# Hybrid decoder trunk, one core: first modulation from 16 separate early chunks, six of them multiplied on TensorE

## The chip, the cores and the metric

One Trainium2 chip, one core of it. The metric is the device time of one execution in microseconds. TensorE (PE), VectorE (DVE), ScalarE (ACT), GpSimd (POOL) and SyncE (SP, used only to issue DMAs) each run their own instruction stream and wait for one another on semaphores.

## What is computed

A two-layer decoder trunk over 256 tokens of width 1024, fp32. The part that matters here is the front of layer 0:

```
mod = silu(c) @ w + b                    # w: 1024 x 3072, c: one vector
shift, scale, gate = split(mod, 3)
h = rms(x, g) * (1 + scale) + shift
z = h @ w_cat                            # pool, conv, RWKV and gate columns
```

Then three token mixers work on columns of z (windowed pooling; a gated causal convolution of 31 taps with a layer norm; RWKV-7), their outputs are gated, summed, projected and added to x with `gate`. A SwiGLU block with its own modulation follows, and in layer 1 a mixture of experts in its place. There are four modulations in all, of the same size.

## The kernel before, in words

The whole trunk is one program; each engine's stream is written out by hand, and its order is the order of the code.

**A modulation.** The weight matrix of 1024 x 3072 is cut into 24 chunks of 128 rows by 1024 columns (512 KB): chunk n has row block k = n mod 8 and column third t = n div 8 (shift, scale, gate). One step on VectorE (`ada_steps`, line 965) multiplies a chunk by the per-partition scalar silu(c) of its row block and adds it to `ada_acc`, 3 x 1024 columns; the first of a third is a TENSOR_SCALAR (985), the others SCALAR_TENSOR_TENSOR (988). When a third is complete, `mod_columns` on PE (1641) sums over the partitions with 128x1 matmuls against ones, one for each 128 columns, into bank 7. `finish_mods` (999) adds the bias and forms the gain; `norm_scale` (1031) and ScalarE's `shifted` (673) then make h.

**Where chunks come from.** The first 12 chunks of layer 0 are loaded by SP in three DMAs of 2 MB (449 to 452) into `ring`, the buffer that also takes the projection weights ("fills"). So fills 0 to 2 of the projection wait until the chunks in their slot are used (`lead_used`, 459). All other chunks, 12 to 23 of this modulation and the 72 of the other three, come through `ada_ring`, three slots, requested by POOL (`ada_chunk`, 557), each when the chunk three before it has been used (`ada_free`).

**The start.** SP issues x, all constants (2504 columns), the lead chunks. PE waits for the constants and x, transposes x (line 2087), sums the squares (`mean_square`), sums 16 modulation columns (`mod_sums(0, 0)`) and begins the mixer. VectorE copies x, does two steps, the root of the norm (`norm_root`), 14 more steps (1418 to 1421), `finish_mods(0, 0)` and the mixer.

**The first blocks of the mixer.** PE makes blocks of 128 columns by 256 tokens, eight K steps each: six "pc" blocks (pooling and convolution inputs), 13 "z" blocks for RWKV, then the low-rank matmuls. Two PSUM banks (`take_za`) are emptied by ScalarE, for z into two `raw` buffers. VectorE does `conv_start` after the last pc block, then `mix_shift` (1049): each z block is mixed with its shifted self, and beside it come modulation steps (two in each of the first four blocks, then one; `ADA_Z`), and one tap of the convolution. The last eight of those 16 steps belong to the second modulation. Between z blocks 7 and 8 PE sums the gate columns of the first modulation. POOL issues chunks 16 to 23, then ten DMAs of small weights (`small_weights`), then four chunks of the second modulation, then does the pooling (583), and further chunks. The rest of the second modulation's steps stands later in the mixer (`BACK_ADA`).

Of the kernel before, what the change touches and what calls it, by code (L numbers as in the profile page):

```python
# [20 lines left out]
P = 128  # L21
# [3 lines left out]
KC = D // P  # L25
NT = SEQ // P
CONV_K = 31
NB_RKV = 12
# [14 lines left out]
TAPS = [(CONV_K - 1) * b // NB_RKV for b in range(NB_RKV + 1)]  # L43
ADA_Z = 1
TAPS0 = 1
# [4 lines left out]
MIX_FILLS = 16  # L50
ADA_LEAD = 12

# [23 lines left out]
P_C = DEPTH * P_W  # L76
# [39 lines left out]
def build_trunk(nc, x_in, consts, params, ada_w, w_in, pool_w, pool_proj, conv_proj, w0_row,  # L116
# [6 lines left out]
    with ctx:  # L123
# [3 lines left out]
        def sem(name):  # L127
            return ctx.enter_context(nc.semaphore(name))
# [181 lines left out]
        def block_of(t, hf):  # L310
# [3 lines left out]

        cst_in, par_in, x_in_tok, small_in = sem("cst_in"), sem("par_in"), sem("x_in_tok"), sem("small_in")
        ada_full = [sem(f"ada_full{i}") for i in range(3)]
        lead_full, lead_used = [sem(f"lead_full{i}") for i in range(ADA_LEAD // 4)], sem("lead_used")
        ada_free, mod_ps, mods_ready = sem("ada_free"), sem("mod_ps"), sem("mods_ready")
# [5 lines left out]
            sem(n) for n in ("x_ready", "xsq_ready", "ssum_ps", "hs_ready", "h_ready", "xt_ps"))  # L324
        c_sig_ready = sem("c_sig_ready")
        pooled, pool_ps, pool_y = sem("pooled"), sem("pool_ps"), sem("pool_y")
# [34 lines left out]

        def cols_of(l, c0, n):
# [80 lines left out]
        def _(sp):  # L445
            sp.dma_start(tokm, x_in.rearrange("(t p) d -> p t d", p=P)).then_inc(x_in_tok, 16)
            sp.dma_start(cst[:, :], consts).then_inc(cst_in, 16)

            for i in range(ADA_LEAD // 4):
                rows, c0 = 4 * P * (i % 2), 1024 * (i // 2)  # L450
                sp.dma_start(v3(ring, 4096 * i, 4, 1024), ada_w[0, 0, rows:rows + 4 * P, c0:c0 + 1024]
                             .rearrange("(k p) c -> p k c", p=P)).then_inc(lead_full[i], 16)

            def mixer_weights(l):
                for i in range(MIX_FILLS):
                    n = MIX_FILLS * l + i
                    s, dmas = FILLS[n]
                    if n < 3:
                        sp.wait_ge(lead_used, 4 * (n + 1))
                    if AFTER[n] is not None:  # L460
                        sp.wait_ge(*AFTER[n])
                    for off, src in dmas:
                        k, w = src.shape[1], src.shape[2]
                        sp.dma_start(fill_at(n, w, off, k), src).then_inc(ring_full[s], 16)

            def ffn_piece(at, slot, n, half):
# [77 lines left out]
        def _(pool):  # L544
# [83 lines left out]
            small_weights(0)  # L628
            pool.wait_ge(cst_in, 16)
            pool.wait_ge(pads_ready, 1)  # L630
            for n in range(4):
                ada_chunk(1, n)
            pooling(0)
            for n in range(4, KC + 3):
                ada_chunk(1, n)
# [14 lines left out]
        def _(act):  # L650
# [33 lines left out]
            def mixer(l):  # L684
                norm_in(2 * l)
                if l == 0:
                    act.wait_ge(pads_ready, 1)
                for b in range(2):
                    evac((l, "pc", b), pu3[:, b, PAD_P:])
# [250 lines left out]
        def _(dve):  # L940
            chain, zd, ada_n = [0], [0], [0]

# [22 lines left out]
            def ada_steps(count):  # L965

                for _ in range(count):
                    n = ada_n[0]
                    ada_n[0] += 1
                    li, t, k = n // 24, n // KC % 3, n % KC  # L970
                    acc = ada_acc[:, 1024 * t:1024 * (t + 1)]
                    lead = n < ADA_LEAD
                    if lead:
                        dve.wait_ge(lead_full[n // 4], 16)
                        chunk, used = ring[:, 1024 * n:1024 * (n + 1)], lead_used
                    else:
                        dve.wait_ge(ada_full[n % 3], 16 * ((n - ADA_LEAD) // 3 + 1))
                        chunk, used = ada_ring[:, n % 3, :], ada_free
                    if k == 0:
                        if li > 0:  # L980
                            if li == 2:
                                dve.wait_ge(za_ready, ZA[0, "mods", 0] + 1)
                            else:
                                dve.wait_ge(mod_ps, (1 if t < 2 else 2) if li == 1 else 3)
                        ins = dve.tensor_scalar(acc, chunk, c_silu[:, k:k + 1], None, ALU.mult)
                    else:
                        dve.wait_ge(*((lead_used, n) if n <= ADA_LEAD else (ada_free, 3 + n - ADA_LEAD)))
                        ins = dve.scalar_tensor_tensor(out=acc, in0=chunk, scalar=c_silu[:, k:k + 1],  # L988
                                                       in1=acc, op0=ALU.mult, op1=ALU.add)
                    ins.then_inc(used, 1)  # L990
# [58 lines left out]
            def mix_shift(l):  # L1049

                for b in range(NB_RKV + 1 + l):
# [10 lines left out]
                    if 4 <= b < 8:  # L1062
                        dve.tensor_scalar(kk_a[:, b - 4, :], dst, pcol(l, "kk_scale", b - 4), None, ALU.mult
                                          ).then_inc(kk_ready, 1)
                    if l == 0 and b < NB_RKV:
                        ada_steps(2 if b < 4 else ADA_Z)
                    if b < NB_RKV:
# [231 lines left out]
            def mixer(l):  # L1299
                norm_in(2 * l)  # L1300
                conv_start(l)
                mix_shift(l)
# [109 lines left out]
            dve.wait_ge(c_sig_ready, 1)  # L1412
            link(dve.tensor_tensor(c_silu[:, :], c_sig[:, :], par[:, P_C:P_C + KC], ALU.mult))
            for t in range(NT):
                dve.wait_ge(xt_ps, t + 1)
                src = ps_t[:, 1024 * t:1024 * (t + 1)].rearrange("p (k n) -> p k n", n=P)
                dve.tensor_copy(xT[:, :, P * t:P * t + P], src).then_inc(x_ready, KC // NT)
            ada_steps(2)
            norm_root(0)
            ada_steps(2 * KC - 2)  # L1420
            finish_mods(0, 0)
# [163 lines left out]
        def _(pe):  # L1585
# [62 lines left out]
            def mod_sums(li, part=None):  # L1648


                c0, c1 = ((0, 16), (16, 24), (0, 24))[2 if part is None else part]
                if part == 0:
                    pe.wait_ge(lead_used, ADA_LEAD)
                mod_columns(li, c0, c1, 7).then_inc(mod_ps, 1)

            def z_parts(w, c):
# [28 lines left out]
            def mixer(l):  # L1685
# [25 lines left out]
                for b in range(4 * l):  # L1711
                    c = slice(P * b, P * b + P)
                    pe.wait_ge(mix_done, ZMIX[l] + NB_RKV + 2)
                    give_za((l, "vres", b), [(w0_sb[VR, c], vres_in[VR, :])])
                pe.wait_ge(kksq_ready, l + 1)
                for b in range(4):
# [368 lines left out]
            for t in range(NT):  # L2085
                for k in range(KC):
                    last = pe.transpose(ps_t[:, 1024 * t + P * k:1024 * t + P * k + P], tokm[:, t, P * k:P * k + P], ident)
                last.then_inc(xt_ps, 1)
            mean_square(0)
            mod_sums(0, 0)  # L2090
            mixer(0)


# [150 lines left out]
```

## Time and profile before

| | us |
|---|---|
| median of 3 runs | 2038.41 (2037.23 to 2041.44) |
| profiled execution | 2044.73 |
| its span | 2042.9 |
| PE busy in the span | 1871.6 (92%) |
| DVE busy | 1458.5 (71%) |
| ACT busy | 956.2 (47%) |
| POOL busy | 103.7 (5%) |

Times inside the span count from its start. The 1.8 us between span and execution lie around it. A PE that is busy is not PE at its peak: two records stand for one fp32 matmul (two passes), and the granted clock is a column of its own. On every row the part in brackets is the idle time of that engine just before, with what ended it.

### The profile page before, as it was taken

The numbers are of one execution on the slowest core, as the hardware profiler recorded it, in microseconds if no ns is written. First come the engines' busy times: TensorE is split into PE (matmuls) and PEld (weight loads), VectorE is DVE, ScalarE is ACT, GpSimd is POOL, SyncE is SP. The second block draws the span as 40 slices with busy tenths as digits, with TensorE's granted clock in tenths as the row PEclk, the third lists the DMA queues.
The fourth block names the chain that finished last, engine by engine and source line by source line (L and its number), as shares of the span: only waits on it lengthen the run. The fifth ranks groups of instructions, "written<-read, shape, count | busy, mean of one in ns | idle before, by whom it ended". The sixth has DMA issues, their size and how long they took to land.

```text
span 2042.9 us, 29280 instructions
## 1 busy us (share of the span) xinstructions
PE 1871.6 (92%) x11534; PEld 1558.4 (76%) x11534; DVE 1458.5 (71%) x1417; ACT 956.2 (47%) x812; POOL 103.7 (5%) x151
## 2 busy tenths in 40 slices
PE   2978989879998989899599999999999999999995
PEld 2857878758887868788488888888888888888884
DVE  5376654665542855533689998999989999889994
ACT  0112121044432131210377776777767777677772
POOL 0130110200002002100000000000000000000000
PEclk7888988889998979989699999999999999999997
DMA  9461341785523514512499998999989999899990
GB/s 347 152 237 43 116 176 47 270 276 185 185 89 116 173 66 169 185 43 82 150 346 367 358 375 315 355 362 371 370 301 363 368 371 370 304 357 371 371 357 21
DMA packets 220521, 504.57 MB, mean 247 GB/s; under 512 B 9808, under 2 KB 36560, under 8 KB 220320
## 3 DMA queue, kind: packets, MB, share of 16 engines
q1 hardware_dynamic: 207680, 458.56, 61.6%
q0 software_dynamic: 12768, 44.96, 6.4%
q8 instruction: 56, 0.92, 0.2%
q14 instruction: 17, 0.14, 0.0%
HBM read 502.43 MB, written 1.05 MB: 246 GB/s over the span
## 4 chain that ended last, share of the span: by engine, by line
PE 78%; DVE 12%; DMA 4%; issue 3%; ACT 2%; DVEq 0%; POOL 0%; SPq 0%; ACTq 0%; POOLq 0%
PE ps L1589 23%; PE ps L1968 17%; PE ps L1970 17%; PE ps L1969 17%; DMA wide<-in_ada_w 4%; DVE wide L988 2%; DVE conv_y L1122 2%; DVE w_lo L1325 2%; PE ps L1984 1%; PE ps L2147 1%; DVE scr L963 1%; DVE rkv L1059 1%; ACT w_hi L813 1%; DVE tmp L1058 1%; DMA cst<-in_consts 0%
## 5 line engine op out<-in xcount | busy, mean ns | idle before, releaser
L1325 DVE TENSOR_TENSOR w_lo<-ring,w_hi 128x2048 fp32r<-128x2048 f32 x369 | 840.2, 2291 | 144.9 <-ACT w_hi L813 144.8
L813 ACT ACTIVATE w_hi<-ring 128x2048 fp32r<-128x2048 f32 x369 | 707.7, 1919 | 323.0 <-PE ps L1970 319.1
L1968 PE MATMUL ps<-w_hi,f_hi 128*128 128x512 f32 x1072 | 426.5, 398 | 9.2 <-DVE f_lo L1426 7.5
L1970 PE MATMUL ps<-w_hi,f_lo 128*128 128x512 f32 x1072 | 419.6, 391 | 0.0
L1969 PE MATMUL ps<-w_lo,f_hi 128*128 128x512 f32 x1072 | 419.2, 391 | 0.0
L1589 PE MATMUL ps<-h,ring 128*128 128x256 f32 x1392 | 322.5, 391 | 10.6 <-ACT h L677 5.6
L1589 PEld LDWEIGHTS ps<-h,ring 128*128 128x128 f32 x1392 | 267.7, 194 | 53.7 <-issue 8.7
L1968 PEld LDWEIGHTS ps<-w_hi,f_hi 128*128 128x128 f32 x1072 | 202.3, 189 | 51.5 <-issue 9.3
L1970 PEld LDWEIGHTS ps<-w_hi,f_lo 128*128 128x128 f32 x1072 | 202.2, 189 | 44.0
L1969 PEld LDWEIGHTS ps<-w_lo,f_hi 128*128 128x128 f32 x1072 | 202.6, 189 | 40.5
L1968 PE MATMUL ps<-w_hi,act_hi 128*128 128x512 f32 x536 | 213.7, 399 | 8.8 <-DVE act_lo L1341 8.0
L1969 PE MATMUL ps<-w_lo,act_hi 128*128 128x512 f32 x536 | 211.8, 395 | 0.0
L1970 PE MATMUL ps<-w_hi,act_lo 128*128 128x512 f32 x536 | 210.7, 393 | 0.0
L988 DVE SCALAR_TENSOR_TENSOR wide<-wide,c_silu 128x1024 f32<-128x1024 f32 x74 | 95.9, 1296 | 58.3 <-DMA wide<-in_ada_w 54.3
L1968 PEld LDWEIGHTS ps<-w_hi,act_hi 128*128 128x128 f32 x536 | 100.5, 187 | 34.0 <-DVE act_lo L1341 8.9
L1970 PEld LDWEIGHTS ps<-w_hi,act_lo 128*128 128x128 f32 x536 | 100.8, 188 | 24.3
L1969 PEld LDWEIGHTS ps<-w_lo,act_hi 128*128 128x128 f32 x536 | 101.0, 188 | 22.4
L658 ACT ACTIVATE sg<-ps 128x256 f32<-128x256 f32 x32 | 12.3, 384 | 170.9 <-PE ps L1589 170.9
L1589 PEld LDWEIGHTS ps<-scr 64*64 64x64 f32 x2752 | 79.6, 137 | 11.2 <-issue 10.2
L1589 PE MATMUL ps<-scr 64*64 64x64 f32 x2752 | 83.9, 222 | 2.0 <-issue 1.6
L671 ACT ACTIVATE h<-x 128x2048 f32<-128x2048 f32 x5 | 9.5, 1909 | 122.6 <-DVEq L1319 99.2
L1122 DVE SCALAR_TENSOR_TENSOR conv_y<-conv_a,par,conv_y 128x256 f32<-128x256 f32 x120 | 62.8, 525 | 3.5
(278 smaller groups left out, 1581.4 us busy)
## 6 DMA issues: line engine op xcount, KB each, us to landing
ring<-in_moe_w SPq DMA_DIRECT2D x336, 1024.0 KB, 7.1
wide<-in_ada_w POOLq DMA_DIRECT2D x84, 512.0 KB, 4.9
ring<-in_w_in SPq DMA_DIRECT2D x20, 2048.0 KB, 8.9
ring<-in_ffn_w SPq DMA_DIRECT2D x66, 512.0 KB, 4.5
ring<-in_w_o SPq DMA_DIRECT2D x4, 2048.0 KB, 11.3
ring<-in_ada_w SPq DMA_DIRECT2D x3, 2048.0 KB, 21.2
ring<-in_rwkv_proj SPq DMA_DIRECT2D x2, 2048.0 KB, 7.8
ring<-in_w_in SPq DMA_DIRECT2D x2, 1024.0 KB, 7.9
```

The source lines that it names most:

```text
L813: act.activation(w_hi[:, slot % N_SPLIT, :], pieces[:, slot, :], ACT.Identity).then_inc(hi_ready, 1)
L963: dve.reciprocal(a, a).then_inc(inv_in, 1)
L988: ins = dve.scalar_tensor_tensor(out=acc, in0=chunk, scalar=c_silu[:, k:k + 1], in1=acc, op0=ALU.mult, op1=ALU.add)
L1058: link(dve.tensor_tensor(tmp[rows, :], z[:, 0:SEQ], z[:, 1:SEQ + 1], ALU.subtract))
L1059: dve.scalar_tensor_tensor(out=dst, in0=tmp[rows, :], scalar=mu, in1=z[:, 1:SEQ + 1], op0=ALU.mult, op1=ALU.add).then_inc(mix_done, 1)
L1122: ins = dve.scalar_tensor_tensor(out=cy[:, b, :], in0=ca[:, b, j:j + SEQ], scalar=pcol(l, "conv_w", b * CONV_K + j), in1=cy[:, b, :], op0= ...
L1325: dve.tensor_tensor(w_lo[:, slot % N_SPLIT, :], pieces[:, slot, :], w_hi[:, slot % N_SPLIT, :].bitcast(f32), ALU.subtract).then_inc(split_ ...
L1589: return pe.matmul(dst, lhs, rhs, start=start, stop=stop, **kw)
L1968: pe.matmul(dst, lh, rh, start=first, stop=False, skip_group_check=True)
L1969: pe.matmul(dst, lh, rl, start=False, stop=False, skip_group_check=True)
L1970: return pe.matmul(dst, ll, rh, start=False, stop=last, skip_group_check=True)
L1984: last = pe.transpose(ps_t[:, 1024 * t + P * j:1024 * t + P * j + P], act_sb[:, t, P * j:P * j + P], ident)
```

## The change

The first 16 chunks, the shift and scale thirds, are all requested by SP at the start, in nine DMAs, into buffers that are first needed later (`scr`, `rkv_t`, `merged_t`), so that `ring` is free for the projection's fills at once. Chunks 0 to 5 are multiplied on PE (`lead_rows`): silu(c) of the row block is a weight operand of one column, the chunk streams past it in two halves of 512, and the row of 1024 sums collects in banks 5 and 6; ScalarE copies that row to `v_first[0:1]`. VectorE does steps 6 to 15 alone, so it has 10 in place of 16 before the first projection. `lead_sums` on PE adds, for each of the first eight columns, the row (one-partition weight operand) and VectorE's partial sum, and takes the other eight from VectorE alone. Of the constants only the first 256 columns (identity and ones) are loaded at the start, the others behind fill 1. Modulation steps move: 12 (chunks 16 to 27) stand right after the first norm, ahead of `conv_start`, and 4 beside z blocks 0, 2, 4 and 9. POOL requests seven chunks of the second modulation before it starts the pooling, in place of four.

```
-ADA_Z = 1
+ADA_PC, ADA_Z = 12, (0, 2, 4, 9)
...
-ADA_LEAD = 12
+ADA_LEAD, LEAD_PE = 16, 6
+LEAD_DMAS = ((0, 2), (2, 2), (4, 2), (6, 2), (8, 2), (10, 2), (12, 2), (14, 1), (15, 1))
...
+        def lead_at(n, count=1):
+            tile, first = (scr, n) if n < 12 else (rkv_t, n - 12) if n < 15 else (merged_t, 0)
+            return tile[:, 1024 * first:1024 * (first + count)]
+        def lead_landed(n):
+            i = max(i for i, (first, _) in enumerate(LEAD_DMAS) if first <= n)
+            return lead_full[i], 16
...
-            sp.dma_start(cst[:, :], consts).then_inc(cst_in, 16)
-            for i in range(ADA_LEAD // 4):
-                rows, c0 = 4 * P * (i % 2), 1024 * (i // 2)
-                sp.dma_start(v3(ring, 4096 * i, 4, 1024), ada_w[0, 0, rows:rows + 4 * P, c0:c0 + 1024]
-                             .rearrange("(k p) c -> p k c", p=P)).then_inc(lead_full[i], 16)
+            sp.dma_start(cst[:, 0:C_BONES], consts[:, 0:C_BONES]).then_inc(cst_in, 16)
+            for i, (n, count) in enumerate(LEAD_DMAS):
+                rows, c0 = P * (n % KC), 1024 * (n // KC)
+                sp.dma_start(lead_at(n, count).rearrange("p (k c) -> p k c", c=1024),
+                             ada_w[0, 0, rows:rows + count * P, c0:c0 + 1024].rearrange("(k p) c -> p k c", p=P)
+                             ).then_inc(lead_full[i], 16)
...
-                    if n < 3:
-                        sp.wait_ge(lead_used, 4 * (n + 1))
...
+                    if n == 1:
+                        sp.dma_start(cst[:, C_BONES:], consts[:, C_BONES:]).then_inc(cst_more, 16)
...
             small_weights(0)
-            pool.wait_ge(cst_in, 16)
             pool.wait_ge(pads_ready, 1)
-            for n in range(4):
+            for n in range(ADA_PC - KC + 3):
                 ada_chunk(1, n)
+            pool.wait_ge(cst_more, 16)
             pooling(0)
-            for n in range(4, KC + 3):
+            for n in range(ADA_PC - KC + 3, KC + 3):
                 ada_chunk(1, n)
...
-                norm_in(2 * l)
                 if l == 0:
+                    square_x(0)
+                    root(rstd[:, :])
+                    act.wait_ge(mod_row_ps, 1)
+                    act.activation(v_first[0:1, :], ps_t[0:1, 5 * 512:7 * 512], ACT.Identity).then_inc(mod_row, 1)
+                    shifted(0, hT, h_ready)
                     act.wait_ge(pads_ready, 1)
+                else:
+                    norm_in(2 * l)
...
-            chain, zd, ada_n = [0], [0], [0]
+            chain, zd, ada_n = [0], [0], [LEAD_PE]
...
-                    if k == 0:
+                    if k == 0 or n == LEAD_PE:
...
-                    if l == 0 and b < NB_RKV:
-                        ada_steps(2 if b < 4 else ADA_Z)
+                    if l == 0 and b in ADA_Z:
+                        ada_steps(1)
...
                 norm_in(2 * l)
+                if l == 0:
+                    ada_steps(ADA_PC)
                 conv_start(l)
...
-            ada_steps(2)
+            ada_steps(KC - LEAD_PE + 1)
             norm_root(0)
-            ada_steps(2 * KC - 2)
+            ada_steps(KC - 1)
             finish_mods(0, 0)
...
+            def lead_rows(first, last):
+                for n in range(first, last):
+                    pe.wait_ge(*lead_landed(n))
+                    for h in range(2):
+                        ins = mm(bank(5 + h, 512, 0, 1), c_silu[:, n:n + 1], lead_at(n)[:, 512 * h:512 * h + 512],
+                                 n == 0, n == LEAD_PE - 1)
+                return ins
+            def lead_sums():
+                pe.wait_ge(mod_row, 1)
+                pe.wait_ge(lead_used, KC - LEAD_PE)
+                for c in range(KC):
+                    mm(bank(7, 24)[:, c:c + 1], v_first[0:1, P * c:P * c + P], cc(C_ONES, 1, 0, 1), True, False)
+                    mm(bank(7, 24)[:, c:c + 1], ada_acc[:, P * c:P * c + P], cc(C_ONES, 1), False, True)
+                pe.wait_ge(lead_used, ADA_LEAD - LEAD_PE)
+                for c in range(KC, 2 * KC):
+                    last = mm(bank(7, 24)[:, c:c + 1], ada_acc[:, P * c:P * c + P], cc(C_ONES, 1))
+                last.then_inc(mod_ps, 1)
...
+                pe.wait_ge(cst_more, 16)
                 pe.wait_ge(kksq_ready, l + 1)
...
+            pe.wait_ge(c_silu_ready, 1)
+            lead_rows(0, 2)
             mean_square(0)
-            mod_sums(0, 0)
+            lead_rows(2, LEAD_PE).then_inc(mod_row_ps, 1)
+            lead_sums()
             mixer(0)
```

## Rows read from the trace of the kernel before

**Rows 1.** Chain that ended last, in order of time: start us, us, what.

```profile
39.52 6.86 DMA wide<-in_ada_w
...
47.84 6.97 PE ps L1589 x32
56.41 27.25 PE ps L1589 x112
...
139.69 7.17 PE ps L1589 x10
```

**Rows 2.** Timeline, layer 0: last pc evacuation, first and last mixing of a z block.

```profile
80.23 0.38 ACT L658 ACTIVATE conv_b_<-ps 128x256 f32<-128x256 f32 x1 [3.07 <-PE ps L1589]
...
84.17 0.42 DVE L1058 TENSOR_TENSOR tmp<-raw 128x256 f32<-128x256 f32 x1 [1.93 <-ACT raw L658]
...
138.17 0.48 DVE L1059 SCALAR_TENSOR_TENSOR lora_in<-tmp,par,raw 128x256 f32<-128x256 f32 x1
```

**Rows 3.** Groups by line, VectorE, 84 to 139 us, forms kept apart.

```profile
L988 DVE SCALAR_TENSOR_TENSOR wide<-wide,c_silu 128x1024 f32<-128x1024 f32 x14 | 19.0, 1360 | 2.8 <-DMA wide<-in_ada_w 2.2
```

**Rows 4.** Windows: us, then PE, PEld, DVE, ACT, POOL busy, PEclk, DMA share, GB/s.

```profile
50.00:55.00 5.00, 4.79 (x23) 4.70 (x23) 0.17 (x1) 0.00 (x0) 0.00 (x0) 0.50 0.19 77
...
60.00:65.00 5.00, 5.00 (x20) 4.22 (x19) 0.00 (x0) 0.38 (x1) 0.00 (x0) 0.79 0.01 3
...
145.00:150.00 5.00, 3.39 (x8) 1.43 (x5) 0.00 (x0) 2.15 (x4) 0.00 (x0) 0.50 0.00 0
```

**Rows 5.** DMA issues and rates (40 slices of 1.5 us), 0 to 60 us.

```profile
GB/s 0 117 401 432 461 390 418 407 401 418 407 410 407 410 418 404 407 415 199 264 404 399 360 311 350 23 273 393 404 416 408 403 178 281 27 0 0 0 0 0
...
ring<-in_ada_w SPq DMA_DIRECT2D x3, 2048.0 KB, 21.2
...
wide<-in_ada_w POOLq DMA_DIRECT2D x7, 512.0 KB, 7.2
cst<-in_consts SPq DMA_DIRECT2D x1, 1252.0 KB, 8.6
gate_r<-in_x SPq DMA_DIRECT2D x1, 1024.0 KB, 5.0
```

**Rows 6.** Timeline of the start, PE and VectorE.

```profile
9.89 3.68 PE L2087 MATMUL ps<-cst,gate_r 128*128 128x128 f32 x16 [9.89 <-DMA cst<-in_consts]
...
16.89 5.82 PE L1589 MATMUL ps<-h,cst 128*128 128x256 f32 x16 [3.33 <-ACT h L671]
18.25 0.75 DVE L985 TENSOR_SCALAR wide<-ring,c_silu 128x1024 f32<-128x1024 f32 x1 [3.36 <-DMA ring<-in_ada_w]
...
23.21 1.75 DVE L963 RECIPROCAL rstd<-rstd 128x256 f32<-128x256 f32 x1
24.88 8.13 DVE L988 SCALAR_TENSOR_TENSOR wide<-ring,c_silu,wide 128x1024 f32<-128x1024 f32 x6
...
55.24 3.26 DVE L1035 SCALAR_TENSOR_TENSOR h<-x,gain,rstd 128x256 f32<-128x256 f32 x8
```

**Rows 7.** Timeline, layer 1, projection and low-rank matmuls.

```profile
640.68 71.94 PE L1589 MATMUL ps<-h,ring 128*128 128x256 f32 x320 [3.98 <-ACT h L677]
...
709.16 0.39 ACT L658 ACTIVATE raw<-ps 128x256 f32<-128x256 f32 x1 [3.07 <-PE ps L1589]
...
714.40 1.09 PE L1589 MATMUL ps<-w_sb,cst 1*128 1x512 f32 x2 [1.78 <-ACT lora_in L703]
...
718.56 1.02 ACT L705 ACTIVATE scr<-ps 128x1024 f32<-128x1024 f32 x1 [4.30 <-PE ps L1589]
```

**Rows 8.** Timeline, sums of the eight gate columns in layer 0.

```profile
107.66 1.84 PE L1589 MATMUL ps<-cst,wide 128*128 128x1 f32 x16
```

**Rows 9.** Line 561 (POOL requests of modulation chunks), 0 to 300 us.

```profile
DMA to landing us min/median/max: 3.7/5.1/13.8
```

**Rows 10.** Timeline, POOL, first small weight to next chunk request.

```profile
95.94 0.52 POOL L570 DMA_DIRECT2D lora_w<-in_w  x1
...
101.43 1.09 POOL L561 DMA_DIRECT2D wide<-in_ada_w  x2
```

More of the change, by code:

```diff
@@ L312, in block_of @@
             return t[:, :, P * hf:P * hf + P]
-        cst_in, par_in, x_in_tok, small_in = sem("cst_in"), sem("par_in"), sem("x_in_tok"), sem("small_in")
+        cst_in, cst_more, par_in, x_in_tok, small_in = sem("cst_in"), sem("cst_more"), sem("par_in"), sem("x_in_tok"), sem("small_in")
         ada_full = [sem(f"ada_full{i}") for i in range(3)]
-        lead_full, lead_used = [sem(f"lead_full{i}") for i in range(ADA_LEAD // 4)], sem("lead_used")
+        lead_full, lead_used = [sem(f"lead_full{i}") for i in range(len(LEAD_DMAS))], sem("lead_used")
+        mod_row_ps, mod_row = sem("mod_row_ps"), sem("mod_row")
         ada_free, mod_ps, mods_ready = sem("ada_free"), sem("mod_ps"), sem("mods_ready")
@@ L324, in build_trunk @@
             sem(n) for n in ("x_ready", "xsq_ready", "ssum_ps", "hs_ready", "h_ready", "xt_ps"))
-        c_sig_ready = sem("c_sig_ready")
+        c_sig_ready, c_silu_ready = sem("c_sig_ready"), sem("c_silu_ready")
         pooled, pool_ps, pool_y = sem("pooled"), sem("pool_ps"), sem("pool_y")
@@ L973, in ada_steps @@
                     if lead:
-                        dve.wait_ge(lead_full[n // 4], 16)
-                        chunk, used = ring[:, 1024 * n:1024 * (n + 1)], lead_used
+                        dve.wait_ge(*lead_landed(n))
+                        chunk, used = lead_at(n), lead_used
                     else:
@@ L986, in ada_steps @@
                     else:
-                        dve.wait_ge(*((lead_used, n) if n <= ADA_LEAD else (ada_free, 3 + n - ADA_LEAD)))
+                        dve.wait_ge(*((lead_used, n - LEAD_PE) if lead else (ada_free, 3 + n - ADA_LEAD)))
                         ins = dve.scalar_tensor_tensor(out=acc, in0=chunk, scalar=c_silu[:, k:k + 1],
@@ L1412, in _ @@
             dve.wait_ge(c_sig_ready, 1)
-            link(dve.tensor_tensor(c_silu[:, :], c_sig[:, :], par[:, P_C:P_C + KC], ALU.mult))
+            dve.tensor_tensor(c_silu[:, :], c_sig[:, :], par[:, P_C:P_C + KC], ALU.mult).then_inc(c_silu_ready, 1)
+            dve.wait_ge(c_silu_ready, 1)
             for t in range(NT):
@@ L1648, in mod_sums @@
             def mod_sums(li, part=None):
-                c0, c1 = ((0, 16), (16, 24), (0, 24))[2 if part is None else part]
-                if part == 0:
-                    pe.wait_ge(lead_used, ADA_LEAD)
+                c0, c1 = (16, 24) if part == 1 else (0, 24)
                 mod_columns(li, c0, c1, 7).then_inc(mod_ps, 1)
+            def lead_rows(first, last):
[15 more added lines that the diff above has]
+                last.then_inc(mod_ps, 1)
             def z_parts(w, c):
```

## The prediction

> **What bounds the kernel now.** I read the page first, for the profiled execution's own time (2044.73 us; its span is 2042.9) and the busy shares, then the chain of waits in order of time, because a change at the front of a kernel is worth what it takes off that chain. Up to 140 us two pieces of the chain belong to the first modulation. The sixteenth weight chunk is requested only at 39.52, when a slot of the three-slot ring on POOL's queue comes free, and lands 6.86 us later; one VectorE step and 32 matmul records of column sums follow, and the first projection matmul starts at 56.41 [rows 1]. The second is less visible: the chain leaves PE during the 13 z blocks and comes back to it at 139.69, the low-rank matmuls [rows 1]. In between it runs over VectorE: the first z block is mixed at 84.17 and the thirteenth is done at 138.65 [rows 2], 54.5 us of nearly gapless work, of which 16 are modulation steps (14 of them take 1360 ns on average) [rows 3].
>
> The clock of TensorE has to be read beside it: 0.50, that is 1.2 GHz, through the column sums (50 to 55), risen on average to 0.79 in 60 to 65, and 0.50 again at 145 to 150 after the wait for VectorE [rows 4].
>
> Everything from 139.69 on follows in a chain to the end and every DMA there is released by work of the chain, so a shift there is a shift of the end. I look for it nowhere else.
>
> **The change part by part.**
>
> Landing. All 16 chunks now stand in SP's queue behind x and 256 columns of constants (0.13 MB instead of 1.28). In the trace 6.19 MB (x, constants, 368 columns of parameters, three POOL chunks, the first four lead chunks) are there at 18.25, when the first step starts, and the row of rates shows about 405 GB/s from 3 us on [rows 5, 6]; (18.25 - 2.9) us x 0.405 MB/us = 6.2 MB, so the queue is in order and POOL's 1.76 MB are all ahead. In the same way the new order gives: chunks 6 and 7 (7.13 MB) at 20.5, 8 and 9 at 23.1, chunk 15 (11.33 MB) at 30.9, the first projection fill (13.43 MB) at 36.1. The fills no longer wait for VectorE. Nine SP issues instead of three: the three lead landings took a median of 21.2 us [rows 5], far longer than an issue, so they cost nothing as long as the queue is never empty.
>
> The Trainium skill, "DMA: Bandwidth & Descriptors", Specifications, gives about 358 GB/s as a core's limit at HBM, which speaks against asking for everything at once: by it chunk 15 would come at 34.5 and chunks 6 and 7 at 22.8, and the sum below would be 2 us worse. The rows show 400 and more for most of the first 27 us, so I keep 405.
>
> TensorE's lead. Transposes need x (5.0 us after its issue [rows 5], so 5.7) and now only the small constants: they start at about 6.3 instead of 9.89 [rows 6] and end at 10.0. Each chunk then costs two 512-column matmuls of two passes each. A pass of a 512-column fp32 moving operand takes 0.855 us at 1.2 GHz (eight such passes fill the 7.17 us of 139.69) and 0.43 at 2.4 (x2 in 1.09, overlapped ends, in layer 1) [rows 1, 7]. No row shows a weight operand of one column, so whether these raise the clock is open. The nearest rows, the low-rank and the column-sum matmuls, ran 7 us each without leaving 0.50, whereas the 128x256 sums of squares that start at 16.89 take 5.82 us, which is about seven passes at the slow and nine at the fast level [rows 1, 6, 7]. I take: chunks 0 and 1 slow (8 x 0.855 = 6.8, to 16.8), sum of squares 5.8 (to 22.6), chunks 2 to 5 fast (16 x 0.43 = 6.9, to 29.5). Bounds: all fast, 24.8; all slow, 36.3. ScalarE's copy of the row is about 1.1 us (1.02 for 1024 columns [rows 7]). Then 32 records of sums for the first eight columns, at the slow price (6.97 / 32 = 0.218 each [rows 1]) 7.0 us, to 37.8.
>
> VectorE's lead has 10 steps instead of 16. Steps 6 (0.75) and 7 (1.37) end at 22.7, step 8 lands 23.1 and ends 23.9; the root of the norm (2.25, from the end of the sums of squares at 22.71 to that of the reciprocal at 24.96 [rows 6]) to 26.2; seven steps at 1.37 to 1.39 (six in 8.13 [rows 6]) to 36.0. So here it is VectorE, not the landing at 30.9, that ends last, and TensorE's first sums (37.8) end a little later still.
>
> Second eight columns: 16 records, slow 3.5 us, fast 1.84 [rows 1, 8]. Before, all 16 columns (32 records, 6.97) came after the last step. I take slow, the level of the sums of before: 41.3. From the end of the sums to the first projection matmul it took 1.6 us (54.81 to 56.41 [rows 1]); so it starts at 42.9, after the fill's landing at 36.1. **Gain at the front: 56.41 - 42.9 = 13.5 us.** The clock ramp at the start of the projection is left as it was.
>
> The 12 steps put ahead of the convolution. VectorE is free 2.1 us after the first projection matmul (58.50 against 56.41 [rows 1, 6]), at 45.0, and was idle until the pc blocks ended; TensorE needs 23.8 us for those (56.41 to the last evacuation at 80.23 [rows 1, 2]). Three chunks are in the ring; each other one is requested when the chunk three before it is done. The first step ends at 45.8. A landing takes L = 5.1 (median; 3.7 to 13.8 [rows 9]). POOL's queue also has the small weights between chunks 23 and 24, 5.5 us of issues [rows 10], which now stand in the way of chunk 24. Chain: chunk 16 done, L, 19, 20, 21 done, ten small issues, L, 24 done, L, 27 done; 58.9 + 3L = 74.2 us. pc ends at 66.7, so the convolution starts 7 us late and the first mix at 76.6, some 6 us behind.
>
> z blocks. VectorE's work there was 54.5; 12 steps (12 x 1.30; the mean of 1360 ns holds three slowed beside POOL's pooling) and a DMA wait of 2.2 go [rows 3]: 36.7, and it ends at 113.3. POOL's pooling, and with it the slowing of VectorE by POOL, only moves to the first z blocks; it stays in the 36.7. TensorE now sets the end: in layer 1, where nothing holds it, the last z block is evacuated 68.5 us after the first projection matmul (640.68 to 709.16 [rows 7]); with 1.9 for the eight mod columns [rows 8] that is 113.3, 2.4 for evacuation, mixing and two activations gives 115.7, and I add 1.1 us (an estimate) because two PSUM banks and two buffers take up most but not all of the 6 us lag: 116.8 instead of 139.69, **22.9 us earlier, 9.4 of it from here.**
>
> The low-rank matmuls. TensorE now waits about 2.5 us for them, not 9.7. Layer 1 shows the case: from 714.40 the sigmoid starts after 4.16 us [rows 7], where layer 0 takes 7.17 [rows 1]. **3.0 us more**; bound, nothing. After that both layers show the same low clock, so nothing further.
>
> Edits without a price: the constants' remainder goes behind two fills in SP's queue (1.15 MB, 3 us; POOL needs it 30 us later, PE later still); the three chunk tiles lie in buffers first written in the z blocks or later; ScalarE's row copy stands ahead of the shift, which waits for VectorE anyway. If that cover went, each would cost its own 1 to 3 us.
>
> Sum: 13.5 + 9.4 + 3.0 = 25.9, say 26 us. Against the profiled 2044.73 it gives 2018.7. The median of the runs shown, 2038.41, is 6.3 below the profiled execution, and I take the 26 off it: 2012.4.
>
> **The rivals.**
> - Slow rows: the clock does not rise for any row matmul of chunks 2 to 5 (36.3), sums to 44.5, second sums to 48.0, projection at 49.6. Gain 19: 2019. For it: the two narrow stretches at 0.50 [rows 1, 4]; against: the sums of squares stand right before. 0.12.
> - Fast rows: the row matmuls raise the clock themselves; VectorE's 36.0 ends last, projection at 41.3, the lag a little smaller relative to it. Gain 28: 2010. 0.12.
> - Later landings: the queue with nine small requests gives 358 instead of 405 GB/s; the whole VectorE lead moves by 2 to 4 us: 2015. The page cited above states that figure. The rows are against it. 0.08.
> - Late ring: L is 7.7 instead of 5.1, the 12 steps end 7.8 us later, nearly all of it reaches TensorE: 2019. 0.06.
> - Slower than before: the same chain with a larger L. VectorE's z work is then the bound, and the end of mixing is back at 138.65 when the first mix starts at 102.0, the steps end at 99.6, so 58.9 + 3L = 99.6 and L = 13.6. At L = 15.1 it is 4.5 us slower, 2043. The 13.8 in [rows 9] shows such a landing, but it is the longest of all, and once the first three fills are in, SP asks for no other until the fourth pc block is done. 0.03.
> - No net effect (the time goes into a wait I do not see): 0.03, 2038.
>
> **How the numbers follow.** The forecast has 0.56, 2012.4, with its own range of 2008 to 2017. The range reaches to fast rows plus a clock that is still up at the projection (3 us more, less the spread of the runs) on one side, 2004, and to the slow rows and late ring together on the other, 2024; some 0.1 to 0.15 is left out. A measurement of this kernel can tell about 0.2%, 4 us: only the last two cases are not faster. Faster 0.94, same 0.03, slower 0.03.
>
> **What would show it.** In the changed profile: the first projection matmul at 41 to 44 (49 or more: slow rows); VectorE's seven lead steps without DMA waits between them; the last of the 12 steps at 70 to 76 with three waits for the ring; PE nearly gapless from there to about 114; low-rank matmuls at about 117 and taking 4.2 us. The prediction is wrong if PE waits for VectorE in the z blocks for more than 4 us in all, or if the time saved by 120 us is not there at the end.

## The result, and the profile after

The changed kernel takes 2030.99 us (median of 20 runs, 2027.35 to 2036.49) against 2040.26 for the kernel before in the same runs: ratio 0.9958, 95% interval 0.995 to 0.9967. It is faster by about 9 us, a third of the 26 forecast, and lies outside the forecast's range. The profiled execution took 2029.06 us, its span is 2027.1.

To see where the time came from and where it went, follow one event after another in three profiled executions: the two of the kernel before show how far one kernel scatters, 5.5 us by layer 1 and 7 at the end (start times in us, from the timelines; the second execution is the run b2 below).

| event | before | before, second execution | changed | changed less second |
|---|---|---|---|---|
| first projection matmul | 56.41 | 56.29 | 41.11 | -15.2 |
| low-rank matmuls, layer 0 | 139.69 | 139.63 | 120.49 | -19.1 |
| reciprocal behind them | 160.47 | 160.40 | 140.55 | -19.9 |
| pooling matmuls, layer 0 | 183.92 | 183.85 | 164.00 | -19.9 |
| first `pool_a` matmul (first p gate), layer 0 | 193.66 | 193.31 | 177.31 | -16.0 |
| pooling matmuls, layer 1 | 760.57 | 755.08 | 739.25 | -15.8 |
| the same `pool_a` matmul, layer 1 | 768.36 | 762.86 | 753.66 | -9.2 |
| end of the span | 2042.9 | 2035.9 | 2027.1 | -8.8 |

19.9 us are won by 164 us. Then 3.9 and 6.6 are lost again, in the same stage of each layer. That stage, from the pooling matmuls to the first `pool_a` matmul (called "the stage" from here on), holds the pooling matmuls, three sets of 64x64 products and the projection of the first p gate. It took 9.74 and 7.79 us before (9.46 and 7.78 in the second execution) and takes 13.31 and 14.41 now, though the change edits nothing in it.

The timeline of the changed kernel shows the start, on PE and VectorE (compare [rows 6]):

```profile
6.62 3.67 PE L2129 MATMUL ps<-cst,gate_r 128*128 128x128 f32 x16 [6.62 <-DMA cst<-in_consts]
...
11.67 5.43 PE L1611 MATMUL ps<-scr,c_silu 128*1 128x512 f32 x8 [1.38 <-DMA scr<-in_ada_w]
...
17.03 3.72 PE L1611 MATMUL ps<-h,cst 128*128 128x256 f32 x16
20.68 7.03 PE L1611 MATMUL ps<-scr,c_silu 128*1 128x512 f32 x16
23.55 0.75 DVE L1004 TENSOR_SCALAR wide<-scr,c_silu 128x1024 f32<-128x1024 f32 x1 [0.40 <-DMA scr<-in_ada_w]
34.58 1.28 DVE L1007 SCALAR_TENSOR_TENSOR wide<-merged,c_silu,wide 128x1024 f32<-128x1024 f32 x1
35.91 3.58 PE L1611 MATMUL ps<-cst,wide 128*128 128x1 f32 x16 [1.25 <-DVE wide L1007]
41.11 1.19 PE L1611 MATMUL ps<-h,ring 128*128 128x256 f32 x2 [1.62 <-ACT h L690]
```

Read it as a race of two lists. TensorE has the row done at 27.71 and its first sums by 34.7; VectorE's last lead step ends at 35.86, and the second sums start 0.05 us later. VectorE ends last.

The chain that ended last, in order of time (start us, us, what; compare [rows 1]):

```profile
44.15 5.93 DMA wide<-in_ada_w
...
53.60 0.51 POOL lora_w L583
...
59.08 8.37 DMA wide<-in_ada_w
67.47 0.76 DVE wide L1004
68.24 0.28 issue
68.52 7.12 DMA wide<-in_ada_w
...
82.64 5.38 PE ps L1611 x16
...
120.49 6.46 PE ps L1611 x10
...
167.14 0.69 PE ps L1611 x32
167.83 3.61 issue
```

Three landings of ring chunks, 5.9 to 8.4 us each, are on the chain, with the small weights' issues between the first and the second. The last line is new: 3.61 us in which PE waits for nothing that the profile shows. The timeline of PE has it, with its twin in layer 1:

```profile
167.14 0.69 PE L1611 MATMUL ps<-scr,rkv 64*64 64x64 f32 x32 [0.19 <-ACT pool_a L749]
171.45 0.69 PE L1611 MATMUL ps<-scr,rkv 64*64 64x64 f32 x32 [3.61 <-issue]
172.07 5.41 PE L1611 MATMUL ps<-h,ring 128*128 128x256 f32 x16
...
742.38 1.02 PE L1611 MATMUL ps<-scr,rkv 64*64 64x64 f32 x51 [0.19 <-ACT pool_a L749]
746.99 0.69 PE L1611 MATMUL ps<-scr,rkv 64*64 64x64 f32 x13 [3.59 <-issue]
747.62 6.20 PE L1611 MATMUL ps<-h,ring 128*128 128x256 f32 x16
```

And the kernel before, in the same place of layer 0, with the gates of layer 1 as the last line:

```profile
187.05 1.16 PE L1589 MATMUL ps<-scr,rkv 64*64 64x64 f32 x64 [0.19 <-ACT pool_a L730]
188.14 1.99 PE L1589 MATMUL ps<-h,ring 128*128 128x256 f32 x8
191.82 1.99 PE L1589 MATMUL ps<-h,ring 128*128 128x256 f32 x8 [1.69 <-issue]
...
764.80 3.72 PE L1589 MATMUL ps<-h,ring 128*128 128x256 f32 x16
```

Call the place of the stall the cut. In layer 0 it lies 40 MATMUL records earlier in the changed kernel: 32 of the 64 products, and 8 gate records. Exactly 40 MATMUL and 40 LDWEIGHTS records have been added ahead of it: 12 row matmuls and 8 more column sums, two passes each. So the cut seems to stay at one place in TensorE's code, counted in instructions, with the added code pushing the products across it (tested below). The windows (us, then PE, PEld, DVE, ACT, POOL busy, PEclk, DMA share, GB/s) show the second half of the bill: the granted clock is below 1.00 behind each stall, and 16 gate records take 5.41 and 6.20 us where 3.72 is the price without one.

```profile
20.00:27.00 7.00, 7.00 (x19) 1.58 (x18) 5.45 (x6) 0.42 (x1) 0.00 (x0) 1.00 1.03 410
...
60.00:70.00 10.00, 10.00 (x49) 8.79 (x48) 1.52 (x2) 1.16 (x3) 1.26 (x3) 1.00 1.04 373
...
120.00:125.00 5.00, 4.51 (x10) 2.40 (x11) 0.00 (x0) 0.34 (x1) 0.00 (x0) 0.62 1.04 404
...
172.00:178.00 6.00, 6.00 (x32) 4.94 (x22) 1.50 (x3) 0.00 (x0) 0.00 (x0) 0.72 0.02 5
...
748.00:754.00 6.00, 6.00 (x18) 4.86 (x18) 1.02 (x2) 0.00 (x0) 0.00 (x0) 0.61 0.01 3
```

What is loaded there? The profile's page lists a DMA queue "q8 instruction" with 57 packets and 0.93 MB in the whole span, 16.3 KB each. In the DMA view of 168 to 169 us one of them stands among 199 packets of a 2 MB projection fill, which SP issued at 164.10, as the r gates (the 64 records ahead of the pooling matmuls) end:

```profile
q1 hardware_dynamic: 199, 0.41, 104.5%
q8 instruction: 1, 0.02, 6.0%
```

The theory: TensorE's code comes in blocks of 16 KB, and a block that is asked for while a fill keeps all DMA engines busy comes late. The Trainium skill, "Advanced Engine Details and Errata", ISA Cache, says that an engine's instruction cache has lines of 16 KB or 256 instructions; the packets' size here agrees. The rival: position costs nothing and the gain is lost to something else of the change, such as the new DMAs.

### The profile page after: what moved, and what is told of

Same layout as the page of the kernel before. It is cut to its first block, busy times and chain, and to the rows that moved or that the text cites. A ratio compares the mean times of both kernels' runs of the same rounds, so it can differ in the third digit from the quotient of the medians.

```text
span 2027.1 us, 29354 instructions
## 1 busy us (share of the span) xinstructions
PE 1882.9 (93%) x11574; PEld 1561.0 (77%) x11574; DVE 1450.3 (72%) x1411; ACT 956.9 (47%) x813; POOL 100.7 (5%) x147
## 4 chain that ended last, share of the span: by engine, by line
PE 78%; DVE 11%; DMA 5%; issue 3%; ACT 2%; POOL 0%; DVEq 0%; SPq 0%; ACTq 0%; POOLq 0%
PE ps L1611 23%; PE ps L2010 17%; PE ps L2012 17%; PE ps L2011 17%; DMA wide<-in_ada_w 4%; DVE w_lo L1346 2%; DVE wide L1007 2%; DVE conv_y L1141 1%; PE ps L2026 1%; DMA scr<-in_ada_w 1%; PE ps L2192 1%; DVE scr L982 1%; ACT w_hi L832 1%; DVE h L1054 1%; DVE rstd L982 0%
## 5 line engine op out<-in xcount | busy, mean ns | idle before, releaser
L1007 DVE SCALAR_TENSOR_TENSOR wide<-wide,c_silu 128x1024 f32<-128x1024 f32 x70 | 90.1, 1287 | 64.5 <-DMA wide<-in_ada_w 61.1
```

## The experiments

Each ratio is to the kernel before, timed on the same chip.

**Repeats.** The changed kernel once more, and one execution of the kernel before (the column "second execution" above).

> The changed kernel once more, for a second profile. Theory A (part of the gain is given back later, at places where PE waits for nothing that the profile shows and then runs at the lower clock): ratio 0.995 to 0.997; the low-rank matmuls of layer 0 again start 18 to 20 us earlier than before, and between them and the end 4 to 10 us of that are lost again, with the two 3.6 us stalls at the same matmuls (layer 0 and layer 1, after the 64x64 products). Rival (the loss behind the front is the scatter of one profile): the stalls stand elsewhere or nowhere, and the lead at the low-rank matmuls is kept to the end.

> The kernel before once more, for a second profile: the scatter of its stages. Theory A: stages before 290 us agree within 1 us with the first profile, and the unexplained PE stalls stand at the same matmuls. Rival: they move from run to run.

Measured: 2029.59 us, 0.9951 (0.9933 to 0.9968); one run of the kernel before at 2037.73. The two stages take 13.14 and 14.05 us again, and 9.46 and 7.78 in the kernel before. The loss belongs to the kernel, not to one execution.

**One half of the change each.** `front_only` keeps the new start and puts the 16 steps beside the z blocks as before; `steps_only` keeps the start of before and moves the steps.

```
front_only (against the changed kernel):
-            for n in range(ADA_PC - KC + 3):
+            for n in range(4):
...
-                    if l == 0 and b in ADA_Z:
-                        ada_steps(1)
+                    if l == 0 and b < NB_RKV:
+                        ada_steps(2 if b < 4 else 1)
...
-                if l == 0:
-                    ada_steps(ADA_PC)
steps_only: the reverse of these lines, in the kernel before
```

> The changed start, with the 16 steps back beside the z blocks as before. If front and step move add up as in the profile of the changed kernel (15.3 at the first projection matmul, 3.9 in the z blocks): first projection matmul at 41, low-rank matmuls at about 124 to 125, 4 us slower than the changed kernel. Rival (the 12 steps ahead of the convolution cost as much as they bring, since their ring meets the fills): low-rank matmuls at 120 to 122, time as the changed kernel.

> The start of before, with 12 of the 16 steps ahead of the convolution. First projection matmul at 56. If the ring's landings of 8 to 11 us were due to the fills that SP asks for while the pc blocks run: the same collision here, low-rank matmuls at 135 to 136, 4 us before those of before. If the collision comes only with the earlier fills of the new start: landings of 5, low-rank matmuls at 130 to 132, 8 to 10 us earlier than before.

Measured: `front_only` 2036.19 us, 0.9983 (0.9971 to 0.9994); `steps_only` 2031.92, 0.9963 (0.995 to 0.9976). The half with the larger gain at its own place gave less at the end. `front_only` is 15.6 us ahead at the low-rank matmuls (124.0), and its two stages take 12.87 and 14.20 us. `steps_only`, with TensorE's code as it was, is only 6.3 ahead there (133.38), between the two cases that I had named, but its stages take 9.60 and 7.78. The loss goes with the new start, which brings the added TensorE code, and not with the moved steps. `front_only` is 6.6 us slower than the changed kernel, where I expected 4. The steps also gain more with the old start (6.3 us) than with the new one (3.5, from 124.0 to 120.49): the three landings on the chain of `steps_only` take 5.09, 6.38 and 6.84 us.

**Code alone.** `before_pad80` adds nothing but 80 semaphore increments at the head of TensorE's stream to the kernel before; `after_pad96` and `after_pad176` add increments to the changed kernel (96 at the head; 120 there and 56 before the second column sums).

```
+            for _ in range(80):
+                pe.sem_inc(pe_pad, 1)
             pe.wait_ge(cst_in, 16)
```

> The kernel before with 80 semaphore increments put at the head of PE's stream, where PE waits some 9 us for its first data: as many instructions as the change adds to PE there (12 row matmuls and 8 row sums, each two passes of a weight load and a matmul). Nothing else changes. Theory A (the stalls come where the end of a block of PE's code falls into the 64x64 products): the 3.6 us stalls of the changed kernel appear at the same matmuls in both layers, and the kernel is 8 to 11 us slower than before. Rival (the stalls belong to the changed data flow, such as the fills that come earlier): ratio 0.999 to 1.001.

> The changed kernel with 96 increments at the head of PE's stream. Theory A: the block ends move again, by 96 of 256 instructions, to the 64x64 products before the present place in layer 0 and to the start of the third products in layer 1; the stalls move with them, by that many instructions. Whether they are shorter is open: 0.990 to 0.998. Rival: no stall moves, ratio as the changed kernel.

> The changed kernel with 176 semaphore increments in PE's stream (120 at its head, 56 ahead of the wait for the last modulation steps), so that with the 80 of the change the code behind them lies 256 instructions later than before. Theory A with blocks of 256 instructions (16384 bytes each by the DMA records): the stalls stand as in the kernel before (1.7 us at the gate matmuls of layer 0, none in layer 1), and the kernel is 8 to 10 us faster than the changed kernel, ratio to before 0.990 to 0.992; 1 or 2 us less if the increments reach into the path. Rival: ratio 0.995 to 0.997 as the changed kernel.

Measured: `before_pad80` 2053.67 us, 1.0069 (1.0054 to 1.0084). The increments are not free: the transposes begin at 13.14 in place of 9.89 and the first projection matmul at 59.08. At the low-rank matmuls this delay is 2.4 us (142.08). The two stages take 12.97 and 13.50 us, 9 more than in the kernel before; some 2.5 of the 14 us are in neither. The stalls stand at the same products as in the changed kernel, within one record (timeline of PE):

```profile
189.37 0.73 PE L1590 MATMUL ps<-scr,rkv 64*64 64x64 f32 x33 [0.19 <-ACT pool_a L731]
193.42 1.07 PE L1590 MATMUL ps<-scr,rkv 64*64 64x64 f32 x31 [3.32 <-issue]
...
764.83 1.03 PE L1590 MATMUL ps<-scr,rkv 64*64 64x64 f32 x52 [0.19 <-ACT pool_a L731]
769.58 0.45 PE L1590 MATMUL ps<-scr,rkv 64*64 64x64 f32 x12 [3.71 <-issue]
769.96 5.41 PE L1590 MATMUL ps<-h,ring 128*128 128x256 f32 x16
```

`after_pad96` takes 2017.86 us, 0.9898 (0.988 to 0.9916): 12 us faster than the changed kernel by adding instructions, although they delay its first projection matmul by 6 us, to 46.88. Both stages take 7.78. I had expected the stalls to move with the block ends; instead neither stage has one (timeline of PE, layer 0):

```profile
172.12 1.16 PE L1612 MATMUL ps<-scr,rkv 64*64 64x64 f32 x64 [0.19 <-ACT pool_a L750]
```

The two stages give 12.2 us and the delay takes 5.0 of them at the pooling matmuls (168.99 against 164.00); some 5 of the 12 us are in no row that I read. `after_pad176` adds 176 to the 80 of the change, 256 in all, and the cut comes back to the gates of layer 0, within one record of its place in the kernel before:

```profile
181.76 1.78 PE L1612 MATMUL ps<-h,ring 128*128 128x256 f32 x7
185.37 2.21 PE L1612 MATMUL ps<-h,ring 128*128 128x256 f32 x9 [1.83 <-issue]
```

Its stages take 9.88 and 7.78, as before. Its time misses what I expected, 2034.3, 0.9969 (0.9955 to 0.9983) in place of 0.990 to 0.992, as its increments lie on the path (first projection matmul at 54.76, 13.7 us later than in the changed kernel). Eighty instructions at the head are enough for both stalls, without any other part of the change; the rival is out.

**Small weights later.** In the changed kernel the ten small-weight requests of POOL move behind the pooling.

```
-            small_weights(0)
             pool.wait_ge(pads_ready, 1)
...
             pooling(0)
+            small_weights(0)
```

> The changed kernel with the ten small weights requested by POOL behind the pooling in place of ahead of chunk 24. If the 12 steps are late because their last chunks are requested behind those ten and then meet the fills of the pc blocks: chunks 24 to 27 land 4 to 6 us sooner, the convolution starts at 70 to 72 instead of 76.9, the 4.3 us wait of PE in the z blocks goes, low-rank matmuls 4 to 6 us earlier, ratio to before 0.9925 to 0.994. Rival (it is the bandwidth that the fills take, whoever asks first): convolution at 75 to 77, ratio as the changed kernel.

Measured: 2025.81 us, 0.9933 (0.9916 to 0.995), some 4 us faster than the changed kernel. The convolution starts at 71.18 in place of 76.87 and the low-rank matmuls at 114.80 in place of 120.49. The landings stay slow (the DMA share in 60 to 70 is 1.03), but chunk 24 is no longer requested behind ten others. The chain has the landings without the issues between them:

```profile
43.91 6.16 DMA wide<-in_ada_w
...
53.06 5.18 DMA wide<-in_ada_w
...
60.62 9.33 DMA wide<-in_ada_w
```

They take 20.7 us together, against 21.4 in the changed kernel; what left the chain is the 5.5 us of the ten issues (53.60 to 59.08 there). PE's wait in the z blocks falls from 4.3 to 1.7 us, where I had expected it to go.

**The fill later.** This separates "a code block costs 3.6 us wherever it is met" from "it is held up by the fill". No TensorE instruction is added; SP's fill waits until the third products are done. `late_both` joins it with the edit above, and `before_late_fill` makes it in the kernel before.

```
                     if AFTER[n] is not None:
                         sp.wait_ge(*AFTER[n])
+                    if i == 9:
+                        sp.wait_ge(amat_ps, 3 * (l + 1))
```

> The changed kernel, in which the 2 MB fill that SP issues as the first four r gates end (at 164.10 in layer 0) waits until TensorE has made the third 64x64 products, in both layers; no TensorE instruction is added, so the block of TensorE's code ends at the same matmul as in the changed kernel. Theory that the stall there is a code load held up by that fill's packets: the stalls of 3.61 and 3.59 us fall to 1.7 us or less (what the stall at 191.82 of the kernel before took), the 16 gate matmuls behind them go from 5.4 and 6.2 us back towards 3.7, the stage from the pooling matmuls to pool_a takes some 10 to 11 us in place of 13.3 and 14.4, and the time is near 2022 us (ratio to the kernel before 0.990 to 0.992). Rival, that a code block costs its 3.6 us wherever it is met, whatever else moves: the stalls stay, the ratio stays at 0.995 to 0.996. Rival, that the fill is needed sooner than I think: PE waits for the ring's landing at the gates behind it and the time is 2030 us or more.

> Both single edits on the changed kernel: the ten small weights requested behind the pooling, and the 2 MB fill behind the third 64x64 products; no instruction of TensorE added. If the two losses are separate, their gains add: 4 us from the small weights (2025.81 against 2029.59 for the changed kernel), and 7 to 8 us from the fill if a code load held up by it is what stalls TensorE: near 2018 us, ratio 0.989. If the code block costs the same wherever it is met: 2026 us, ratio 0.993.

> The kernel before, with the same edit as in the run above it: the 2 MB fill waits for the third 64x64 products in both layers. Theory that the delay pays only where a block of TensorE's code is loaded beside that fill at those products: here the block ends among the first gate matmuls in layer 0 (1.69 us at 191.82) and nowhere near in layer 1, so at most 1.7 us plus the clock is to be won and the fill, now issued near 188.2 in place of 184.02, still covers that point; the stages stay at 9.7 (8 to 12) and 7.8 us and the ratio is within 0.998 to 1.002. If the delay itself is what pays (the rows of the ring, the DMA engines left to others), the ratio is 0.995, as 10 us were won by it in the changed kernel.

Measured: `late_fill` 2019.46 us, 0.9901 (0.9884 to 0.9918); `late_both` 2015.13, 0.9885 (0.9866 to 0.9904). In the timeline of `late_fill` the cut is at the same records, but costs next to nothing, and the gates run at the full price:

```profile
165.56 0.69 PE L1613 MATMUL ps<-scr,rkv 64*64 64x64 f32 x32 [0.19 <-ACT pool_a L751]
166.74 0.69 PE L1613 MATMUL ps<-scr,rkv 64*64 64x64 f32 x32 [0.49 <-issue]
167.37 3.72 PE L1613 MATMUL ps<-h,ring 128*128 128x256 f32 x16
...
738.33 1.02 PE L1613 MATMUL ps<-scr,rkv 64*64 64x64 f32 x51 [0.19 <-ACT pool_a L751]
740.21 0.45 PE L1613 MATMUL ps<-scr,rkv 64*64 64x64 f32 x13 [0.86 <-issue]
740.59 3.72 PE L1613 MATMUL ps<-h,ring 128*128 128x256 f32 x16
```

The same packet is there, now ahead of the cut and alone (DMA view of 164 to 165 us of `late_fill`):

```profile
DMA packets 1, 0.02 MB, mean 16 GB/s; under 512 B 0, under 2 KB 0, under 8 KB 0
q8 instruction: 1, 0.02, 5.5%
```

So in the changed kernel the code block came behind packets of the fill. The packet records give its times: it ends at 169.87 and 745.56 in the changed kernel, at 190.31 in the kernel before, and at 165.18 and 738.81 in `late_fill`, and each time TensorE goes on 1.4 to 1.6 us later. That ties the stall to this packet, with the fill beside it or without. The stages take 8.50 and 8.96 us, better than expected, and the two edits of `late_both` add up, 4 and 10 us. `before_late_fill` is a half miss: I expected the fill to still cover the cut in layer 0, but the 1.69 us stall went (stage 7.78 in place of 9.74), so there too it was the fill. In time nothing is seen: 2036.97, 0.9997 (0.9982 to 1.0011), an interval from 3.7 us faster to 2.2 slower, which would hide the 1.7. The 10 us are not won by the delay as such; they come where it uncovers a code load.

**Both losses mended, with the position moved off the path.** The small weights later, and 96 increments in four groups of 24 ahead of waits of layer 0 that TensorE sits out.

```
+                for _ in range(24 * (l == 0)):
+                    pe.sem_inc(pe_pad, 1)
                 pe.wait_ge(lora_ready, 2 * (l + 1))
...
(likewise ahead of the waits for cst_more, sigt_ready and rkk_ready)
```

> The changed kernel with the small weights requested behind the pooling, and with 96 semaphore increments on TensorE set in four groups of 24 ahead of waits of layer 0 that it sits out anyway (2.56 us before the low-rank products, 1.61, 1.51 and 2.09 us behind them). If the loss in the pooling stage is one of code position, the end of the code block leaves the third products in both layers as it did with 96 increments at the head of TensorE's stream (stage 7.78 us in both), without the 6 us that those cost at the front: 2025.8 less 10 to 12, so 2014 to 2016 us, ratio 0.987 to 0.989, if the increments lie inside the waits; each group that does not fit costs up to 2.4 us. If the padding at the head helped by its delay of the front and not by the position, the time stays near 2026 us or is slower.

Measured: 2010.53 us, 0.9861 (0.9843 to 0.9879), the fastest of all: 28 us under the kernel before. Stages 7.78 and 7.79. Some of the increments do not fit their waits (the gates behind start 2 us later than in `late_small`, 144.74 against 142.71), and the time still is better than expected: 15 us under `late_small`, where the two stages give 10.6 (they took 13.04 and 13.15 there). The other 5 or more are in no row that I read.

## Why the prediction was wrong, step by step

- **The front, forecast 13.5 us, measured 15.2.** Chunk 8 was forecast at 23.1 and its step started at 23.55, straight from its landing; the window 20 to 27 shows 410 GB/s. By the figure of the Trainium skill that the prediction cited ("DMA: Bandwidth & Descriptors", Specifications, about 358 GB/s), its 8.18 MB would have come at 25.7, an estimate; the trace does not agree. By that estimate VectorE's lead would have ended near 38.5, so the forecast's sum would have been under 1 us worse and not 2, as the prediction says. VectorE's last step was forecast to end at 36.0 and ended at 35.86. TensorE was faster than the sum had it: chunks 2 to 5 took 7.03 us, the fast price as assumed, but chunks 0 and 1 took 5.43 in place of 6.8, the sums of squares 3.72 in place of 5.8, and the first eight columns 5.9 in place of 7.0. So VectorE ended last, as the rival "fast rows" had it, and its 41.3 us (41.1 by its own terms) is what came (41.11). Its reason, that the row matmuls raise the clock themselves, is not shown: in the repeat a2 the first eight passes run at the fast price from their start (3.59 us). The step that missed is the claim that TensorE's first sums end last.
- **The 12 moved steps and the z blocks, forecast 9.4, measured 3.9** (19.1 at the low-rank matmuls less 15.2). The chain is the one named, three landings with the small weights' issues among them, but the term L was mis-sized: the three on the path took 5.93, 8.37 and 7.12 us, 7.1 on average in place of 5.1, near the 7.7 of the rival "late ring". The median of [rows 9] is taken over 300 us of the kernel before, where the DMA share is 0.66 in 60 to 140 and 0.33 from there on; here the projection's fills run beside the ring (1.04 in 60 to 70). Three times 2.0 us is 6, of which 4.5 are there at the end of the 12 steps (35.8 us behind the first projection matmul, forecast 31.3), and 5.5 at the low-rank matmuls. The 5.5 us of the small weights' issues were priced rightly, and by `late_small` they are what can be won back without a faster landing: 5.7 us at the low-rank matmuls. The prediction took it for a safeguard that SP asks for no further fill until the fourth pc block is done; it asks at 57.66 and 64.57, just when the late chunks are under way.
- **The clock of the low-rank matmuls, forecast 3.0, measured 0.7** (6.46 for 7.17). The wait ahead of them is 2.56 us, as forecast, but behind it the granted clock does not stay up for as long as in layer 1, whose price was taken: it is 1.00 in 110 to 117 and 0.62 in 120 to 125, where the kernel before has 0.88 in 714.4 to 718.5. The prediction's lower bound, nothing, was nearer than its value.
- **"A shift there is a shift of the end. I look for it nowhere else": the step that failed.** 19.9 us were ahead at the pooling matmuls of layer 0, and 10.5 were lost behind them. I costed added TensorE instructions by their own time and not by what they move: 80 of them put the end of a code block into the third products, where a 2 MB fill runs beside the load, in both layers. `before_pad80` shows it with the code alone (stages of 12.97 and 13.50 us in place of 9.74 and 7.79), `late_fill` with the fill alone (8.50 and 8.96 in place of 13.31 and 14.41).
- **The closing sentence** named both signs of error: PE waiting over 4 us for VectorE in the z blocks (4.29 us of idle stand before the matmul at 82.64 in the changed kernel), and time that is there at 120 us and not at the end. Both came.

Sum: 15.2 + 3.9 + 0.7 less 3.9 and 6.6 is 9.3; the medians differ by 9.3. That the two agree so closely is luck, as the sum is read from one execution of each kernel and the two of the kernel before end 7 us apart.

What stays open: why the delayed load is paid twice, by the stall and then by the clock, is seen in the rows (5.41 and 6.20 for 3.72) but not separated by a run. The stage of layer 1 in `late_fill` is 8.96 and not 7.78: the packet travels alone there and TensorE still waits 0.86 us for it. When a block is asked for is in no row, so why it comes late even then is open, and so is why the moved cut costs nothing in `after_pad96`; one reading is that a code packet that starts at 163.56, ahead of the fill's first packets near 170, has arrived in time, and the one at 174.73, within the fill, is not needed before some of the gate records behind the products are done. The 5 us in `after_pad96` and in `late_small_mid96`, and the 2.5 in `before_pad80`, that the stages do not explain stay open too.

## What to carry to other kernels

When a change adds instructions to the engine that bounds a long, unrolled kernel, compare the "issue" rows of the two traces: here a stall that waited for nothing shown, and that moved by just the added instructions, was a code load, and a large fill that started just ahead made it late. Either side can be moved: the fill behind the spot (10 us here, for one wait), or the code by filler, as far as it fits into waits that are sat out anyway. A landing time is a row of its own stretch; where the change puts a chain of landings beside the fills, take it from rows with that load.

## What the runs showed that I had not expected

- Adding 96 instructions that do nothing made the changed kernel 12 us faster, and adding 80 made the kernel before 14 us slower.
- Semaphore increments at the head of TensorE's stream cost about 0.15 us each: 80, 96 and 120 of them put the first transpose at 13.14, 15.58 and 19.26 us, so the last 24 take 3.68.
- One-column weight operands with a 512-column stream run at the fast price: 16 passes in 7.03 us, 0.44 each, at a granted clock of 1.00 (20 to 27), where the low-rank matmuls of 139.69 [rows 1] paid about 0.855.
- TensorE goes on 1.4 to 1.6 us after the end of the code packet that it waits for, in five stalls of three kernels.
